# A gated two-branch transformer block on eight cores: past keys of the mLSTM branch summed with the values into one state per head

### What does this kernel compute?

```python
h = rms_norm(x, g_mix)                       # x: 1024 tokens x 1024
qa, ka, va, fa, qb, kb, vb, ib, fb, ob, ga, gb = split(h @ w_in)
ya = fox_attention(rms(qa), rms(ka), va, logsigmoid(fa + b))      # 8 heads of 64
qb, kb = split(silu(causal_conv4(concat(qb, kb))))
# mLSTM, 4 heads of 128, chunks of 128 tokens; b = cumsum(logf) in a chunk
D       = where(causal, b_t - b_s + logi_s, -inf)
m_t     = max(b_t + m, max_s D)
s       = (q_t . k_s) * exp(D - m_t)
num     = exp(b_t + m - m_t) * (C q_t) + s @ v
den     = exp(b_t + m - m_t) * (n . q_t) + sum_s s
hb      = num / max(|den|, exp(-m_t))
C, n, m = state carried to the next chunk (sums of weighted v k^T and k)
yb      = head_layer_norm(hb) * sigmoid(ob)
x = x + (sigmoid(ga) * (ya @ w_fox_out) + sigmoid(gb) * (yb @ w_mlstm_out)) @ w_o
x = x + (silu(n2 @ w_gate) * (n2 @ w_up)) @ w_down,  n2 = rms_norm(x)
```

### What does the change do?

Key tiles 0 to 6 are no longer multiplied with the queries. In the time of the query projections TensorE transposes them (`turn_kb`, 4 blocks of 128x128 for each tile, into banks 6, 7 and 5 in turn), and VectorE multiplies them by `w_past`, a weight for each key and head, on the way back (`weigh_kb`). Later `past_state` sums their products with the values into a state per head, ScalarE copies the state out of PSUM (`state_out`), and `numerators` takes two products for each head: the masked own tile with its values, and weighted queries with the state. Of the masked weights only the own tile is left. The multiplication of the heads by the inverse denominator and their sums move from VectorE to ScalarE (`ACT.Copy` with `accum_out`). The tiles in SBUF keep their places. Declarations and renamed semaphores are left out of the diff.

```diff
--- before
+++ after
@@ -506,6 +515,22 @@
                     pe.matmul(PS[:, b, :], hi[:, cols], actT_lo[:, k, tok], start=False, stop=False)
                     last = pe.matmul(PS[:, b, :], lo[:, cols], actT_hi[:, k, tok], start=False, stop=k == KT - 1)
                 return last
+
+            def turn_kb(t):
+
+                bank = TURN_BANKS[t % 3]
+                if t == 0:
+                    pe.wait_ge(kb_set, ML_HEADS)
+                    pe.wait_ge(evac, 15)
+                elif t == 1:
+                    pe.wait_ge(evac, 16)
+                elif t == 2:
+                    pe.wait_ge(evac, 14)
+                else:
+                    pe.wait_ge(kb_set, ML_HEADS + t - 2)
+                for h in range(ML_HEADS):
+                    last = pe.transpose(PS[:, bank, h * P:(h + 1) * P], kb[:, h, PAST + t * P:PAST + (t + 1) * P], ident[:])
+                last.then_inc(kb_mm, 1)
 
             def unit_pass(name, product, bank_free, slots=range(4)):
...
@@ -632,6 +657,9 @@
                 if half == 0:
                     pe.wait_ge(own_set, 3)
                     pe.wait_ge(evac, 13)
+                else:
+                    turn_kb(2)
+                    turn_kb(3)
                 for s in range(2 * half, 2 * half + 2):
                     n = query_at("qb", s)
                     pe.wait_ge(raw_in[RAW_AT[n]], 16 * RAW_TIMES[n])
@@ -642,15 +670,22 @@
                                              raw(n)[:, i * BLOCK + j * P:i * BLOCK + (j + 1) * P],
                                              own_h[:, k, :], start=k == 0, stop=k == KT - 1)
                     last.then_inc(whole_used, 1)
-
-
-            pe.wait_ge(evac, 16)
+                    if s == 1:
+                        turn_kb(0)
+                        turn_kb(1)
+                    elif s == 2:
+                        turn_kb(4)
+                        turn_kb(5)
+            turn_kb(6)
 
             def vb_free(b):
                 if b == 0:
                     pe.wait_ge(qa_out, 1)
                 elif b < 5:
                     pe.wait_ge(qb_step, 1)
+                else:
+                    turned = next(t for t in range(OWN - 1, -1, -1) if TURN_BANKS[t % 3] == b)
+                    pe.wait_ge(kb_set, ML_HEADS + turned + 1)
 
             unit_pass("vb", by_token, vb_free)
 
...
@@ -746,34 +781,40 @@
             fill(1)
 
 
-            def keys_queries(h):
-                b = 2 * (h % 2)
-                if h == 0:
-                    pe.wait_ge(probT_even, FOX_PAIRS)
-                    pe.wait_ge(qb_step, 3 + 4 * TAPS)
-                    pe.wait_ge(conv_done, ML_HEADS)
-                elif h == 1:
-                    pe.wait_ge(probT_odd, FOX_PAIRS)
-                else:
-                    pe.wait_ge(sw_set, h - 1)
-                for t in range(TT):
-                    last = pe.matmul(PS[:, b + t // 4, (t % 4) * P:(t % 4 + 1) * P],
-                                     kb[:, h, PAST + t * P:PAST + (t + 1) * P], qbT[:, h, :], start=True, stop=True)
-                last.then_inc(kq_mm, 1)
-
-            def numerators(h):
-
-                cols = slice((h % 2) * (ML_DIM + 1), (h % 2 + 1) * (ML_DIM + 1))
-                pe.wait_ge(sw_set, h + 1)
-                if h == 0:
+            def own_keys_queries():
+
+                pe.wait_ge(probT_even, FOX_PAIRS)
+                pe.wait_ge(qb_step, 3 + 4 * TAPS)
+                for h in range(ML_HEADS):
+                    last = pe.matmul(PS[:, 0, h * P:(h + 1) * P], kb[:, h, PAST + OWN * P:PAST + SEQ], qbT[:, h, :],
+                                     start=True, stop=True)
+                last.then_inc(kb_mm, 1)
+
+            def two_heads_cols(h):
+                return slice((h % 2) * (ML_DIM + 1), (h % 2 + 1) * (ML_DIM + 1))
+
+            def past_state(pair):
+
+                if pair == 0:
+                    pe.wait_ge(kb_set, ML_HEADS + OWN)
                     pe.wait_ge(prob_set, FOX_HEADS)
                     pe.wait_ge(edges_set, 2)
-                elif h == 2:
+                else:
                     pe.wait_ge(inv_rows_set, 1)
-                for t in range(TT):
-                    last = pe.matmul(PS[:, 4 + h // 2, cols], sw[:, h % 2, t, :], vb[:, t, h, :], start=t == 0,
-                                     stop=t == TT - 1)
-                last.then_inc(num_mm, 1)
+                for h in range(2 * pair, 2 * pair + 2):
+                    for t in range(OWN):
+                        last = pe.matmul(PS[:, 4 + pair, two_heads_cols(h)], kb[:, h, PAST + t * P:PAST + (t + 1) * P],
+                                         vb[:, t, h, :], start=t == 0, stop=t == OWN - 1)
+                last.then_inc(kb_mm, 1)
+
+            def numerators(pair):
+
+                pe.wait_ge(num_in, 2)
+                pe.wait_ge(w_set, 3 + pair)
+                for h in range(2 * pair, 2 * pair + 2):
+                    dst = PS[:, 4 + pair, two_heads_cols(h)]
+                    pe.matmul(dst, sw[:, h, :], vb[:, OWN, h, :], start=True, stop=False)
+                    pe.matmul(dst, q_state[:, h, :], state[:, h, :], start=False, stop=True).then_inc(num_mm, 1)
 
             def row_cols(n, k, hi_a, lo_a, bank, col, width, first, last_):
 
...
@@ -820,30 +861,24 @@
                 if j + 1 < FOX_PAIRS:
                     scores(j + 1)
             turn_inverse()
-            keys_queries(0)
+            own_keys_queries()
+            past_state(0)
             values(FOX_PAIRS - 1)
             fill(1 + 2 * FOX_PAIRS)
-            keys_queries(1)
+            past_state(1)
+            numerators(0)
             fill_gb(gb)
-            numerators(0)
-            keys_queries(2)
-            fill_gb(gb + 1)
             numerators(1)
-            keys_queries(3)
-            numerators(2)
-            fill_gb(gb + 2)
-            numerators(3)
-            for n in range(gb + 3, gb + 7):
+            for n in range(gb + 1, gb + 7):
                 fill_gb(n)
             fill_gb(gb + 7)
 
 
 
             pe.wait_ge(yT_lo, 1)
-            pe.wait_ge(sw_set, 4)
             for k in range(FOX_KT - 1):
                 row_slot(FIRST["fox"] + k, k, yfT_hi, yfT_lo, 2, k == 0, False)
-            pe.wait_ge(ml_step, 15)
+            pe.wait_ge(ml_step, 12)
             for j in range(ML_KT):
                 last = pe.transpose(PS[:, 6, j * P:(j + 1) * P], yb[:, j, :], ident[:])
             last.then_inc(yb_turn, 1)
...
@@ -1182,20 +1223,26 @@
                     act.wait_ge(y_mm, j)
                 act.activation(probT[:, 1].rearrange("p b q -> p (b q)"), banks(2, 2), ACT.Copy).then_inc(probT_odd, 1)
                 split_hi(FILL_NEXT[2 + 2 * j])
-                if j in (1, 2):
-                    weights(j - 1)
+                if j == 1:
+                    act.wait_ge(w_arg, 4)
+                    act.activation(w_own[:], w_own[:], ACT.Exp).then_inc(w_set, 1)
                 split_hi(FILL_NEXT[3 + 2 * j])
-            for n in FILL_NEXT[10:]:
-                split_hi(n)
+            split_hi(FILL_NEXT[10])
+            state_out(0)
+            split_hi(FILL_NEXT[11])
             fill_gate(2)
 
 
             split_hi(FIRST["gb1"])
-            weights(2)
-            split_hi(FIRST["gb1"] + 1)
-            weights(3)
+            state_out(1)
             act.wait_ge(yT_set, 1)
             act.activation(yfT_hi[:], yT[:], ACT.Copy).then_inc(yT_hi, 1)
+            split_hi(FIRST["gb1"] + 1)
+            act.wait_ge(ml_step, 5)
+            for j in range(ML_HEADS):
+                first = (j % 2) * (ML_DIM + 1)
+                act.activation(hb[:, j, :], PS[:, 4 + j // 2, first:first + ML_DIM], ACT.Copy, scale=h_stat[:, 1, j:j + 1],
+                               accum_out=h_stat[:, 2, j:j + 1]).then_inc(ml_sq, 1)
             split_hi(FIRST["gb1"] + 2)
             split_hi(FIRST["fox"])
             split_hi(FIRST["gb1"] + 3)
...
@@ -1204,11 +1251,11 @@
             fill_gate(3)
 
             act.activation(stat[:, 1, TT:TT + 1], eps_col[:], ACT.Sqrt)
-            act.wait_ge(ml_step, 9)
+            act.wait_ge(ml_step, 6)
             for j in range(ML_HEADS):
                 act.activation(hsq[:, j, :], hb[:, j, :], ACT.Square, bias=h_stat[:, 2, j:j + 1],
                                accum_out=h_stat[:, 3, j:j + 1]).then_inc(ml_sq, 1)
-            act.wait_ge(ml_sq, ML_HEADS)
+            act.wait_ge(ml_sq, 2 * ML_HEADS)
             act.activation(h_stat[:, 4, :], h_stat[:, 3, :], ACT.Sqrt, bias=eps_col[:],
                            scale=1.0 / ML_DIM).then_inc(ml_root, 1)
             split_hi(FIRST["fox"] + 3)
...
@@ -1422,18 +1469,38 @@
             lo(query_at("qa", 3))
             lo(*unit("vb", 0, 2))
 
-            dve.wait_ge(conv_done, ML_HEADS)
+
+            dve.wait_ge(cols_in, 16 * (ML_HEADS + 1))
+            dve.wait_ge(M_in, 16)
+            dve.tensor_tensor(w_past[:], u_col[:, 0:OWN, :], M_start[:].unsqueeze(1).to_broadcast([P, OWN, ML_HEADS]),
```

(137 more changed lines are left out.)

### What does the profiler show before the change?

The page is one execution under the profiler, slowest core; times in us unless marked ns, Lnnn a source line. Parts: engine busy times, 40 slices in busy tenths (PEclk is TensorE's granted clock), DMA queues, the critical chain, the costliest instruction groups (busy, mean ns, idle before and its releaser), DMA issues.

```text
span 394.5 us, 5135 instructions; the slowest of 8 cores (391.7 to 394.5 us)
## 1 busy us (share of the span) xinstructions
PE 387.9 (98%) x2028; PEld 316.8 (80%) x2028; DVE 260.4 (66%) x304; ACT 215.5 (55%) x265; POOL 56.8 (14%) x53
## 2 busy tenths in 40 slices
PE   6999999999999999999999999999999999999997
PEld 5888868888888888888887788897567888888896
DVE  3560031555999222649359977878677999999982
ACT  4657451811223351332478666447739998787850
POOL 1141450020603202566010000100000000000000
PEclk8999999999999999999999999999999999999999
DMA  7999622315111105820425769898498999999931
GB/s 191 320 333 331 201 69 61 158 59 106 54 53 47 61 15 169 236 90 0 159 108 163 265 214 293 269 363 261 132 327 292 326 334 345 331 321 324 335 146 55
DMA packets 29144, 78.09 MB, mean 198 GB/s; under 512 B 8720, under 2 KB 9976, under 8 KB 29120
## 3 DMA queue, kind: packets, MB, share of 16 engines
q1 hardware_dynamic: 22984, 76.31, 58.1%
q10 hardware_dynamic: 5736, 0.90, 1.9%
q0 software_dynamic: 400, 0.55, 0.5%
HBM read 77.14 MB, written 0.55 MB: 197 GB/s over the span
## 4 chain that ended last, share of the span: by engine, by line
PE 93%; ACT 3%; DVE 2%; DMA 1%; issue 1%; SPq 0%; ACTq 0%; DVEq 0%
PE PS L493 7%; PE PS L494 7%; PE PS L492 7%; PE PS L928 5%; PE PS L926 5%; PE PS L927 5%; PE PS L505 4%; PE PS L507 4%; PE PS L506 4%; PE PS L560 4%; PE PS L561 4%; PE PS L568 4%; PE PS L794 3%; PE PS L783 3%; PE PS L785 3%; PE PS L784 3%
## 5 line engine op out<-in xcount | busy, mean ns | idle before, releaser
L1003 ACT ACTIVATE W_hi<-W_raw 128x1024 fp32r<-128x1024 f32 x113 | 116.0, 1056 | 61.8 <-PE PS L494 17.4
L473 DVE TENSOR_TENSOR W_lo<-W_raw,W_hi 128x1024 fp32r<-128x1024 f32 x104 | 123.2, 1226 | 35.7 <-ACT W_hi L1003 35.5
L492 PE MATMUL PS<-W_hi,actT_hi 128*128 128x512 f32 x128 | 49.9, 390 | 0.0
L494 PE MATMUL PS<-W_hi,actT_lo 128*128 128x512 f32 x128 | 49.8, 389 | 0.0
L493 PE MATMUL PS<-W_lo,actT_hi 128*128 128x512 f32 x128 | 49.8, 389 | 0.0
L473 POOL TENSOR_TENSOR W_lo<-W_raw,W_hi 128x1024 fp32r<-128x1024 f32 x9 | 23.5, 2615 | 100.3 <-ACT W_hi L1003 100.3
L926 PE MATMUL PS<-W_hi,h_hi 128*128 128x512 f32 (+1 forms) x96 | 36.6, 382 | 0.0
L928 PE MATMUL PS<-W_hi,h_lo 128*128 128x512 f32 (+1 forms) x96 | 35.7, 372 | 0.0
L927 PE MATMUL PS<-W_lo,h_hi 128*128 128x512 f32 (+1 forms) x96 | 35.7, 371 | 0.0
L492 PEld LDWEIGHTS PS<-W_hi,actT_hi 128*128 128x128 f32 x128 | 24.0, 188 | 5.0
L494 PEld LDWEIGHTS PS<-W_hi,actT_lo 128*128 128x128 f32 x128 | 24.0, 188 | 5.0
(11 more groups left out here) (238 smaller groups left out, 682.4 us busy)
## 6 DMA issues: line engine op xcount, KB each, us to landing
W_raw<-w_slots SPq DMA_DIRECT2D x125, 512.0 KB, 8.8
xT<-x_by_dim SPq DMA_DIRECT2D x6, 512.0 KB, 12.7
X_first<-x SPq DMA_DIRECT2D x5, 512.0 KB, 19.0
X_more<-x SPq DMA_DIRECT2D x3, 512.0 KB, 19.3
xT<-x_by_dim SPq DMA_DIRECT2D x3, 256.0 KB, 6.2
W_raw<-w_slots SPq DMA_DIRECT2D x2, 256.0 KB, 4.9
rstd_bc<-rstd_row ACTq DMA_DIRECT2D x1, 512.0 KB, 3.8
x_own<-x SPq DMA_DIRECT2D x1, 512.0 KB, 9.7
```

The lines of the kernel that those rows point to most:

```text
L473: return engine.tensor_tensor(lo, raw(n), hi.bitcast(F32), ALU.subtract)
L492: pe.matmul(PS[:, t, :], actT_hi[:, k, tok], hi[:, cols], start=k == 0, stop=False)
L494: last = pe.matmul(PS[:, t, :], actT_lo[:, k, tok], hi[:, cols], start=False, stop=k == KT - 1)
L1003: act.activation(parts(n)[0], raw(n), ACT.Copy).then_inc(hi_set, 1)
```

### How fast was the old version?

| what | before |
|---|---|
| median of 3 runs | 396.14 us (396.11 to 396.77) |
| profiled execution: its time, and the span of its slowest core | 396.3 us, 394.5 us |
| TensorE busy (PE) | 387.9 us, 98% |
| VectorE busy (DVE) | 260.4 us, 66% |
| ScalarE busy (ACT) | 215.5 us, 55% |
| chain that ended last | PE 93%, ACT 3%, DVE 2% |
| PE waits above 0.1 us between 90 and 300 us | 0.3 us (L783, for W_lo), 0.2 us (L774, for sw) |
| W_hi split of one slot, ScalarE (L1003) | mean 1056 ns |
| W_lo split of one slot, VectorE (L473) | mean 1226 ns |

### Faster or slower?

New time over old: 1.005, so close to no change.

| what | before | changed |
|---|---|---|
| median, measured together | 396.14 us | 398.27 us (397.28 to 398.68) |
| ratio, 95% interval | | 1.005, 1.0029 to 1.0072 |
| profiled execution: its time, span of its slowest core | 396.3, 394.5 us | 398.7, 396.9 us |
| TensorE busy | 387.9 us (98%) | 386.1 us (97%) |
| VectorE busy | 260.4 us | 256.7 us |

A forecast was written before the change was run, and what follows sets the result against it. TensorE, 98% busy, was taken to bound the kernel where the change acts. Waits of 6.1 us less 2.7 us of work saved gave 3.4 us slower, about 3 kept: 399.2 us, range 395.8 to 400.8 us.

The forecast's parts named there:

- Work saved: TensorE in the mLSTM: 24 products fewer save 5.4 us, 28 transposes more cost 3.1, fewer shape switches save 0.4; net 2.7 us less.
- two switches of matmul shape fewer: TensorE: two fewer changes between matmul shapes save perhaps 0.4 us.
- No stall at the query projections: While TensorE transposes keys among the query projections, the weighing has room, so no wait was seen there.
- The second numerators wait 1.6 us: TensorE's second numerators wait 1.6 us for ScalarE's copy of the second state, which stands behind a weight split.
- gb+6 late by 1.6 us: ScalarE's split of gb+6 stands behind the four head sums: ready at 11.1 us, wanted at 9.5, wait 1.6 us.
- gb+7 by 0.7: The split of gb+7 follows that of gb+6, at 13.2 us, 0.7 us late.
- yb 1.5 us late: From the split of gb+7 the chain to yb takes 9.0 us as before; TensorE arrives earlier and waits 1.5 us.
- the low part of the last fox slot 0.7: TensorE waits 0.7 us more for the low part of the last fox weight slot.
- the waits, 6.1 us forecast: Sum of TensorE's new waits, from the second numerators to the last fox slot: 6.1 us.
- the step from 3.4 to about 3 us: Waits of 6.1 us less 2.7 us give 3.4 us slower, of which the forecast kept about 3.
- The other side: ScalarE and VectorE, relieved of masked weights, run ahead; no waits form, only work counts: 393.6 us; chance of faster 0.12.

### Why the prediction came true, and where its sizes were off

The changed kernel took 398.27 us beside 396.14 us (ratio 1.005, 1.0029 to 1.0072). The forecast was 399.2 us, slower by 3, from 2.7 us of TensorE work saved and 6.1 us of new waits. Below, gb+n is the weight slot n behind the first of `gb`, yb the output of the mLSTM heads, and the path the stretch on TensorE from the first query product of the mLSTM to the first product of its output weights: 131.6 us before, 134.0 us after.

The main cause of the loss is the move of the head multiplications and sums to ScalarE, ahead of weight splits that TensorE soon wants: it costs 2.7 to 3.0 us. Put back on VectorE, with the rest of the change kept, the kernel is 0.35% faster than before the change (0.9965, 0.9945 to 0.9985), and the path shrinks from 134.0 to 131.0 us. Put on ScalarE in the unchanged kernel, with VectorE's low part of gb+6 moved behind the inverse denominators as in the change, they make the span of cores at full clock 2.7 us longer (396.9 against 394.2 us). Of the 3.0 us that ScalarE's splits from gb+6 on come late, 1.6 us are ScalarE standing idle for the inverse denominators and 1.4 us the sums themselves. With the sums one split further back the path was only 0.95 us shorter, so one place further back does not undo it; a place behind all of those splits was not run. The second cause is the place of the copy of the second state behind a split: with the copy moved ahead, the path fell by 1.9 us, to 132.2. With both repaired, what is left of the change is 2.6 us faster than the kernel before (ratio 0.9935, 0.9906 to 0.9965). In path lengths, 2.9 and 1.9 us lost less 2.4 gained give the 2.4 us by which the changed kernel's path is longer; its time is 2.1 us longer.

Point by point:

- **Work saved: 2.7 us, from 24 products fewer at 0.224 us (5.4), 28 transposes more at 0.11 us (3.1), and 0.4 us for two switches of matmul shape fewer.** The first two terms held, the third did not show. The transposes pushed the start of the mLSTM products back by 3.2 us (from 95.6 to 98.8 us behind the first query product). From there to the end of the path TensorE took 36.0 us before and 35.2 us after; with 0.8 and 5.5 us of waits in them, counted from start to start of its products, that is 5.4 us less work. Together 2.2 us are saved, not 2.7. In the chain the first weight product behind the values of the fox branch takes 0.43 us in place of 0.24, but both kernels have as many such switches. With both causes of the loss repaired the path is 2.4 us shorter than before. The Trainium skill ("TensorE: Matmul & The Clock Gate", "Terms") says of the transpose mode that it is four times faster for FP32. Here transposes of 128x128 followed each other every 0.109 us and products of that size every 0.224 us, a factor of two; the measurement decides.
- **No stall at the query projections.** Right. VectorE stood idle for 2.7 and 2.3 us ahead of the first two pairs of the seven multiplications, and TensorE shows no wait there.
- **The second numerators wait 1.6 us for the state copied behind a split.** Measured 1.6 us (1.57). TensorE frees the ring place at 257.7 us, ScalarE splits until 258.8 and copies until 259.1.
- **gb+6 late by 1.6 us, since its split stands behind the denominators and the head sums, and gb+7 by 0.7.** Measured 1.4 and 0.2 us. Both stages ran as told, the second shorter.
- **yb 1.5 us late, the low part of the last fox slot 0.7.** Measured 1.0 and 0.5 us.
- **The mis-sized term: the waits, 6.1 us forecast.** Measured from start to start of TensorE's products they come to 5.5 us (4.6 us by the list of waits for the same five). The forecast laid whole durations end to end, but neighbouring instructions of one engine overlap by about 0.1 us: five splits took 4.85 us, not 5.3, and four low parts 4.6 us, not 4.9. That took most from gb+7 and yb, which stand behind the longest chains. It also left out that the kernel before had such waits of its own, 0.5 us as listed and 0.8 us from start to start, which the new ones replace. These two make the loss 1.4 us smaller than the 3.4 us of the sum, and the 0.5 us of work not saved make it larger again, which leaves the 2.4 us of the path within 0.1 us. So the errors partly cancelled, which is luck, and the step from 3.4 to about 3 us had no working behind it.
- **The other side, 393.6 us with no waits at all.** It did not come about by itself: the waits formed. 396.1 less 2.7 us would be 393.4, not 393.6. The repaired kernel came 2.6 us (1.4 to 3.7) below the kernel before on its own chip.

What makes the order matter is that ScalarE does not overtake. In the changed kernel it stood idle for 3.76 us ahead of a split, for the last 2.4 us of which the second state's products were done and could have been copied, and 1.90 us ahead of the sums, with splits to do behind them. The Trainium skill ("TensorE: Matmul & The Clock Gate", "Architectural detail: the array is 16× 32×32, not 1× 128×128") says that ScalarE and VectorE "are strict FIFO"; the trace agrees, with these 3.76 and 1.90 us. And the delay could come through to the end because TensorE had so little room: in the kernel before yb was done at 274.8 us, and TensorE wanted it at 275.1.

### What carries over to other kernels?

When an engine off the critical path prepares operands for one that is 98% busy, walk its list in order: a step that waits for the busy engine's latest result must not stand ahead of preparation that could run at once. Price a change as work saved less waits made, and place each new step behind the event that releases it in time; here one copy behind the wrong split and four sums on the wrong engine turned 2.6 us of gain into 2.1 us of loss. Taking 1.4 us of work off VectorE gained nothing, since the work then stood in the list of the engine that splits the slots.

### What was not expected of the hardware?

Each `ACT.Copy` with a sum brings an instruction of its own, ACTIVATION_READ_ACCUMULATOR, 0.19 to 0.21 us each, partly overlapped, as the sums of squares did in the kernel before (0.19 us each): four head multiplications with sums took 1.5 us on ScalarE, and the same work took VectorE 1.4 us in three instructions (0.75 us for two multiplications, 0.69 us for the sum), so the move saved nothing even as work. A wait in the list of waits also costs a little more than its number. Slots in a row start a product every 0.23 us; around the wait for gb+6 one start followed the other by 1.75 us, 0.15 us more than the 1.37 us listed and the usual distance together.
